# Filler matmuls on TensorE at the begin and at two norms, and ten bias rows in two groups of five

### What does this kernel compute?

```python
xn = rmsnorm(x, norm_mix_pre)
z = xn @ w_in                        # q, k, v, chunk, pool and gate columns
bias = tab[rel_bucket(dist)]         # 32 buckets x 10 heads, added to the logits
merged = sum(sigmoid(gate_b) * (mixer_b(z) @ p_b) for b in "abcd")
x = x + rmsnorm(merged @ w_o, norm_mix_post)
hn = rmsnorm(x, norm_ffn_pre)
f = (gelu(gate(conv(hn @ w_up))) * val(conv(hn @ w_up))) @ w_down
y = x + rmsnorm(f, norm_ffn_post)
```

### What was edited?

`keep_busy` multiplies the matrix of ones by the identity into a PSUM bank that nobody reads at that time. It is called ahead of the first transposes of x, between their groups, around the broadcast of the first norm, around that of the norm behind the mixer, and around that of the last norm. The bias rows are made in two groups of five, behind units 1 and 2, instead of groups of three, three and four behind units 1, 2 and 3; `urow` has six buffers instead of four, and ScalarE copies and stores the rows in groups of five, two and three.

```diff
+N_UROW = 6
-    urow = sb("urow", [P, 4, 384], F32, R_U)
+    urow = sb("urow", [P, N_UROW, 384], F32, R_U)
...
             for h in range(h0, h1):
                 e.wait_ge(pe.sem, pe.at(("urow", h)))
-                if h >= 4:
-                    e.wait_ge(u_stored[h % 4], 16 * (h // 4))
-                e.activation(urow[:, h % 4, :], ps[:, 4 + h % 3, 0:384], ACT.Copy)\
+                if h >= N_UROW:
+                    e.wait_ge(u_stored[h % N_UROW], 16 * (h // N_UROW))
+                e.activation(urow[:, h % N_UROW, :], ps[:, 4 + h % 3, 0:384], ACT.Copy)\
                     .then_inc(act.sem, act.step(("urow", h)))
...
         hi(unit_no(0, 8, 0, 3))
-        bias_rows(0, 3)
-        bias_rows(3, 6)
-        bias_rows(6, 9)
-        bias_rows(9, N_HEADS)
+        bias_rows(0, 5)
+        bias_rows(5, 7)
+        bias_rows(7, N_HEADS)
...
+        def keep_busy(bank, n):
+            for _ in range(n):
+                e.matmul(ps[:, bank, 0:P], ones[:, :], ident[:, :], start=True, stop=True)
+
         e.wait_ge(pool.sem, pool.at("ident"))
-
+        keep_busy(6, 8)
         e.wait_ge(landed["x"], 16)
         for c in range(KC):
             if c % 4 == 0:
+                if c:
+                    keep_busy(6, 2)
                 e.wait_ge(x_landed[c // 4], 16)
...
         turn(ps[:, 6, 0:72], nrow[:, :], 72).then_inc(pe.sem, pe.step("nrowT"))
+        keep_busy(5, 4)
         e.wait_ge(dve.sem, dve.at("x_diag"))
         e.matmul(ps[:, 7, 0:TOK], ones[:, :], stat[:, 1, :], start=True, stop=True)\
             .then_inc(pe.sem, pe.step("x_rstd"))
+        keep_busy(5, 10)
...
-            else:
-                if j == 1:
-                    e.wait_ge(dve.sem, dve.at("tabx"))
-                    e.wait_ge(dve.sem, dve.at("conv"))
-                bias_rows(3 * j - 3, 3 * j if j < 3 else N_HEADS)
+            elif j == 1:
+                e.wait_ge(dve.sem, dve.at("tabx"))
+                e.wait_ge(dve.sem, dve.at("conv"))
+                bias_rows(0, 5)
+            elif j == 2:
+                bias_rows(5, N_HEADS)
...
         e.wait_ge(m_copied, 16)
+        keep_busy(6, 8)
         e.wait_ge(dve.sem, dve.at(("mix_post", "diag")))
         e.matmul(ps[:, 7, 0:TOK], ones[:, :], stat[:, 1, :], start=True, stop=True)\
             .then_inc(pe.sem, pe.step(("mix_post", "rstd")))
+        keep_busy(6, 8)
...
+        keep_busy(5, 6)
         e.wait_ge(dve.sem, dve.at(("ffn_post", "diag")))
         e.matmul(ps[:, 6, 0:TOK], ones[:, :], stat[:, 1, :], start=True, stop=True)\
             .then_inc(pe.sem, pe.step(("ffn_post", "rstd")))
+        keep_busy(5, 16)
```

More of the change, by code:

```diff
@@ L302, in build @@
     x_landed = [sem(f"x_landed{q}") for q in range(4)]
-    u_stored = [sem(f"u_stored{s}") for s in range(4)]
+    u_stored = [sem(f"u_stored{s}") for s in range(N_UROW)]
     w_landed = [sem(f"w_landed{s}") for s in range(N_RAW)]
@@ L420, in _ @@
                 mix_group(i, h, i * 2 + (1 + h))
-        for s in range(4):
-            sp.wait_ge(u_stored[s], 16 * len(range(s, N_HEADS, 4)))
+        for s in range(N_UROW):
+            sp.wait_ge(u_stored[s], 16 * len(range(s, N_HEADS, N_UROW)))
         sp.dma_start(U[:, :, :], bass.AP(u_dram.ap().tensor, P - 1, [[383, P], [P * 384, N_HEADS], [1, 256]]))\
@@ L775, in bias_rows @@
                 e.wait_ge(act.sem, act.at(("urow", h)))
-                e.dma_start(u_dram.ap()[h], urow[:, h % 4, :]).then_inc(u_stored[h % 4], 16)
+                e.dma_start(u_dram.ap()[h], urow[:, h % N_UROW, :]).then_inc(u_stored[h % N_UROW], 16)
         def z_out(g, side, n, done):
```

### Where does the old version spend its time?

The page is one execution under the profiler, slowest core; times in us unless marked ns, Lnnn a source line. Parts: engine busy times, 40 slices in busy tenths (PEclk is TensorE's granted clock), DMA queues, the critical chain, the costliest instruction groups (busy, mean ns, idle before and its releaser), DMA issues.

```text
span 2072.9 us, 37596 instructions
## 1 busy us (share of the span) xinstructions
PE 1980.6 (96%) x15847; PEld 1906.7 (92%) x15847; DVE 1090.5 (53%) x1130; ACT 734.7 (35%) x631; POOL 76.7 (4%) x183
## 2 busy tenths in 40 slices
PE   7899996799999999999999889999999999999996
PEld 6899994599999999999999889999999999999996
DVE  5233334444444434444763566665675675575575
ACT  4333332334343433333334443333333333333332
POOL 0000002000000000000000011000000000000001
PEclk9999997799999999999999999999999999999997
DMA  7455522386677776666766434556666566666542
GB/s 264 145 169 168 187 82 74 91 281 199 217 223 247 251 226 220 223 200 213 261 237 190 136 122 163 164 170 215 214 210 207 202 210 213 209 211 217 192 157 62
DMA packets 187431, 396.13 MB, mean 191 GB/s; under 512 B 10745, under 2 KB 19985, under 8 KB 185786
## 3 DMA queue, kind: packets, MB, share of 16 engines
q1 hardware_dynamic: 182236, 359.38, 52.8%
q10 hardware_dynamic: 4567, 32.23, 3.8%
q0 software_dynamic: 528, 3.08, 0.5%
HBM read 374.87 MB, written 47.09 MB: 204 GB/s over the span
## 4 chain that ended last, share of the span: by engine, by line
PE 92%; DVE 5%; ACT 2%; issue 1%; DMA 0%; ACTq 0%; SPq 0%; DVEq 0%
PE ps L1682 27%; PE ps L1684 27%; PE ps L1683 27%; PE ps L1663 3%; DVE w_lo L1102 1%; PE ps L1939 1%; PE ps L1896 1%; PE ps L1902 1%; PE ps L1834 0%; ACT w_hi L729 0%; PE ps L1927 0%; DVE vn L1210 0%; DVE m_T L1645 0%; PE ps L1705 0%; ACT Lp L840 0%
## 5 line engine op out<-in xcount | busy, mean ns | idle before, releaser
L1682 PE MATMUL ps<-xn_hi,w_hi 128*128 128x288 f32 x3104 | 924.1, 298 | 23.5 <-DVE w_lo L1102 12.8
L1684 PE MATMUL ps<-xn_hi,w_lo 128*128 128x288 f32 x3104 | 919.0, 296 | 0.0
L1683 PE MATMUL ps<-xn_lo,w_hi 128*128 128x288 f32 x3104 | 917.5, 296 | 0.0
L1102 DVE TENSOR_TENSOR w_lo<-w_raw,w_hi 128x2048 fp32r<-128x2048 f32 (+1 forms) x272 | 614.2, 2259 | 538.7 <-ACT w_hi L729 538.5
L729 ACT ACTIVATE w_hi<-w_raw 128x2048 fp32r<-128x2048 f32 (+1 forms) x272 | 513.9, 1890 | 1017.5 <-PE ps L1684 1006.0
L1682 PEld LDWEIGHTS ps<-xn_hi,w_hi 128*128 128x128 f32 x3104 | 586.2, 189 | 33.6 <-issue 15.0
L1683 PEld LDWEIGHTS ps<-xn_lo,w_hi 128*128 128x128 f32 x3104 | 586.1, 189 | 0.0
L1684 PEld LDWEIGHTS ps<-xn_hi,w_lo 128*128 128x128 f32 x3104 | 585.8, 189 | 0.0
L1682 PE MATMUL ps<-act_hi,w_hi 128*128 128x288 f32 x704 | 207.9, 295 | 2.8 <-DVE act_lo L1557 2.8
L1684 PE MATMUL ps<-act_hi,w_lo 128*128 128x288 f32 x704 | 208.5, 296 | 0.0
L1683 PE MATMUL ps<-act_lo,w_hi 128*128 128x288 f32 x704 | 207.9, 295 | 0.0
(11 more groups left out here) (295 smaller groups left out, 1479.8 us busy)
## 6 DMA issues: line engine op xcount, KB each, us to landing
w_raw<-in_w_in SPq DMA_DIRECT2D x104, 1024.0 KB, 6.4
w_raw<-in_w_up SPq DMA_DIRECT2D x88, 1024.0 KB, 5.1
w_raw<-in_w_down SPq DMA_DIRECT2D x44, 1024.0 KB, 5.1
k_half<-in_cache_k SPq DMA_DIRECT2D x64, 256.0 KB, 3.5
v_half<-in_cache_v SPq DMA_DIRECT2D x64, 256.0 KB, 3.3
w_raw<-in_w_o SPq DMA_DIRECT2D x16, 1024.0 KB, 5.2
out<-in_cache_win ACTq DMA_DIRECT2D x32, 512.0 KB, 4.3
w<-in_cache_win SPq DMA_DIRECT2D x40, 256.0 KB, 4.7
```

The lines of the kernel that those rows point to most:

```text
L1102: e.tensor_tensor(w_lo[s][:, 0:k, 0:n], w_raw[slot][:, 0:k, 0:n], w_hi[s][:, 0:k, 0:n].bitcast(F32), ALU.subtract).then_inc(lo_ready, 1)
L1682: e.matmul(dst, w_hi[s][:, r, cols], x_hi[:, k0 + r, :], start=first and r == 0, stop=False)
L1683: e.matmul(dst, w_hi[s][:, r, cols], x_lo[:, k0 + r, :], start=False, stop=False)
L1684: mm = e.matmul(dst, w_lo[s][:, r, cols], x_hi[:, k0 + r, :], start=False, stop=last and r == k - 1)
```

### How fast was the old version?

| what | value |
|---|---|
| time, median of 3 runs (lowest, highest) | 2073.98 us (2072.82, 2075.06) |
| profiled execution: its own time, its span | 2074.67 us, 2072.9 us |
| TensorE matmul busy | 1980.6 us (96%) |
| VectorE busy | 1090.5 us (53%) |
| ScalarE busy | 734.7 us (35%) |
| TensorE's share of the chain that ended last | 92% |
| matmul records from 70 to 80 us, from 80 to 90 us | 66, 77 |

### What was predicted before the run?

Nearly the whole span was taken as TensorE's own matmuls, so only its idle or half-clock stretches could give time back: 7.5 + 0.5 + 0.5 + 2 = 10.5 us, making 2063.5 us, range 2059 to 2069 us.

### Faster or slower?

Change in run time: -0.24%.

The changed kernel takes 2070.68 us, the median of 20 runs, against 2073.75 us for the kernel before, measured beside it: 3.1 us less where 10.5 us were forecast, and above the range of 2059 to 2069 us. Over all runs, and not from the two medians, the ratio is 0.9976, 95% interval 0.9966 to 0.9987: the means, 2068.70 and 2073.61 us, lie 4.9 us apart, since the runs of the changed kernel are spread unevenly. The single runs are as telling as the median: those of the kernel before lie between 2072.02 and 2075.68 us, those of the changed kernel between 2059.56 and 2077.27 us.

The account below looks back on a forecast made before the run.

Parts of the forecast that it names:

- the price of the regrouping: First group grows to five rows, two waiting for banks; third unit starts near 46.5 us instead of 44.5 us.
- the gain in the last transposes: Closing transposes, 0.22 us each at half clock, take half: about 3.5 us less for the 32 after the last addition.
- Rows: First units: bias rows behind the third unit start the fifth 6 us earlier; with 1.4 us from the clock, 7.5 us.
- the full clock behind it: Between 70 and 80 us the clock dip goes with the idle time: 1.4 us gained.
- the strongest way to slower: Wait inside five rows drops the clock, third and fourth units at half clock, fillers outlast waits: 2079 us; slower 0.05.
- The begin: The very begin gains little, as VectorE and ScalarE pace the first units: 0 to 1 us.
- The warm start of the first units: Fillers at the very begin give the first units little, paced by VectorE and ScalarE: 0 to 1 us.
- The norm behind the mixer: Eight fillers at half clock just fill the 3.4 us wait; a warm start saves about 1 us, 0.5 in the sum.
- The last norm: Fillers lose 1.3 us ahead, closing transposes gain about 3.5 us: net 2 us gained.
- The loss ahead: At the last norm, six fillers at half clock take 2.6 us against a 1.3 us wait: 1.3 us lost.

Follow-up runs that it names:

- rows alone: The change with all filler matmuls left out, the two groups of five bias rows and six row buffers kept: 2069.27 us against 2073.07 us for the kernel before.
- late fillers alone: The change without all fillers up to the first norm, the two groups of five rows kept: 2070.56 us against 2074.06 us for the kernel before.
- begin fillers alone: The change without the fillers at the mixer's norm and last norm, groups of five rows kept: 2067.60 us against 2074.06 us for the kernel before.

### Why was the prediction too high, and where it was right?

The main cause: of what was forecast, only the regrouped bias rows gain reliably, and only about half as much as forecast. With every filler left out and the rows regrouped, the kernel took 2069.27 us against 2073.07 us, 3.8 us less; the whole change gained 3.1 us (2070.68 against 2073.75 us). The fillers together bring nothing that the median shows, and they make the time uncertain. Three terms of the sum failed: the price of the regrouping was put too low (3.1 us missing), the gain in the last transposes did not come (3.0 us missing at the last norm), and the delay by the fillers between the transposes of x was put at nothing (3.0 us missing in the profiled execution). By the means the whole change gained 4.9 us and the rows alone 3.5 us, but the intervals of the two ratios overlap (0.9966 to 0.9987, 0.9975 to 0.9993).

- **Rows: forecast 7.5 us, measured 4.4 us (from the end of the transposes of x, the turned x, to the GELU of z: 290.39 us with the rows alone, 294.75 us before).** The mechanism was right: the fifth unit no longer waits 6.3 us for its weights, and from 70 to 80 us TensorE issues 77 matmuls instead of 66. The price was undersized. The forecast had the wait inside the five rows delay the third unit by 2 us and leave the clock alone. With the rows alone the third unit came 3.2 us later, measured from the turned x (27.77 against 24.57 us), and the clock behind it was at half for a while: the third unit took 8.4 us instead of 6.6. Those 1.2 and 1.8 us are most of what is missing. So the fifth unit starts 2.4 us earlier (46.55 against 48.91 us from the turned x) and not 6; the full clock behind it brings another 2.0 us by the GELU, where 1.4 were forecast. The sentence on the strongest way to slower named this very fall of the clock, for two units; one unit suffered it in the traces of the whole change, of the rows alone and of the change without the pairs between the transposes, two in the traces with late fillers alone and begin fillers alone. With three rows and then seven the third unit kept full clock (6.6 us), but a wait of 1.05 us moved into the second group and the fourth unit lost the clock instead. That the wait is what drops the clock is not shown: a fall stood behind each such wait (0.43 to 1.71 us), but in two of the five traces with two groups of five it also fell in or right behind the second group, in which TensorE did not wait at all.

- **The begin: forecast 0 to 1 us gained, measured anything from 2.5 us lost to 4.2 us gained.** The forecast looked at the first units alone and counted no cost for the fillers between the transposes of x. TensorE is the pacing engine there: 48 transposes take 13.80 us without a break, so at half clock each pair adds some 0.96 us, and VectorE passes the delay on: its first multiplication by the norm starts at 25.69 instead of 22.91 us. If the opening fillers have raised the clock, the same twelve transposes take 2.2 us instead of 3.46. Four traces with the same code at the begin had x turned at 22.41, 21.37, 16.88 and 15.75 us; three without those fillers at 19.96, 19.34 and 19.46 us. That is 6.7 us of difference from this stretch alone. The change's 20 runs lie 17.7 us apart, eight of them from 2059.56 to 2066.03 us and twelve from 2069.35 us on; without the fillers at the begin the spread is 4.5 us (rows alone) and 5.3 us (rows with the late fillers). So much of the spread hangs on these fillers, but how the 17.7 us come about is not all traced: with them and without the late ones five runs lay only 6.3 us apart, and the kernel before itself lay 3.7 us apart in one series of 20 runs and 8.0 us in another of 35.

- **The warm start of the first units brought nothing, near the forecast.** The first unit's matmuls start every 0.13 us throughout, where the first half of them had started every 0.24 us, but VectorE's order is unchanged, and its subtraction for the fourth unit comes at 47.65 us against 44.86 us: 2.8 us later, by which the first norm is late as well.

- **The norm behind the mixer: forecast 0.5 us in the sum, about 1 us in the text, measured 0.2 us.** The wait was filled as forecast, 0.4 us instead of 3.4, and the fillers gain 1.7 us up to the first GELU of the feed-forward network (72.79 against 74.48 us from the last squares). Then 1.5 us go back: after the same 3.1 us wait for weights the clock falls in all five traces that have these fillers, and in none of the three that lack them. That it falls was measured; why the fillers should decide it was not settled.

- **The last norm: forecast 2 us gained, measured 1.0 us lost.** The loss ahead was right: 1.1 us, forecast 1.3; the six fillers took 2.9 us instead of the 2.6 of the estimate (from ScalarE's root to the first copy of y, 16.08 against 14.97 us). The gain was not: the forecast took it that the sixteen fillers keep the clock up until the last transposes. They raise it, and eight transposes behind them still run at full pace (four in 0.63 us); then TensorE waits 3.74 us for GpSimd's addition, the window from 2060 us on is at 0.50 again, and 40 transposes (the forecast counted 32) take 7.42 instead of 7.82 us. Only 0.4 us of the loss comes back up to the last copy of y, and the stores behind it take 0.3 us longer.

In the profiled execution of the whole change: 2.5 us lost before the turned x, 4.6 gained to the GELU, 0.2 gained at the mixer's norm, 1.0 lost at the last one with its stores, and 0.5 lost in pieces between; 0.8 us of the span remain (2072.9 less 2072.1), rounding aside.

Left open: begin fillers with the rows, without the late ones, had a median of 2067.60 us, 3 us below the whole change, where the late fillers cost 0.85 us by the stage times above (1.02 lost at the last norm less 0.17 gained at the mixer's). Five runs of a kernel that varies this much do not settle it.

### What carries over to other kernels?

Put fillers only where TensorE waits for someone else; before placing one, ask which engine ends last there, and for how long the wait lasts at the clock the filler itself will run at. At the last norm fillers that ended before the wait did left TensorE idle and the clock low all the same. When work is moved between units, count the buffers it needs: here a group larger than its three banks put a wait into the middle, and the unit behind it ran at half clock for a while as well.

### What did the runs show of the hardware that had not been expected?

Whether eight fillers raise the clock differs from run to run with the same code: they start at 1.60 us and take 3.8 us in each of the traces, and the twelve transposes that follow ran at 3.46 us in the trace of the whole change and at the pace of 2.2 us in the other four. The Trainium skill says on the page "TensorE: Matmul & The Clock Gate", section "What's actually happening", that the watch on activity runs free of the kernel's start, so that the point where the clock rises varies. The traces agree that it varies, with 6.7 us between the earliest and the latest turned x; no run here shows that this is the reason.

The 48 transposes of x in one piece did not raise the clock: they keep one pace over their 13.80 us, and the broadcast 1.1 us behind them takes 1.33 us in the kernel before, where it takes 0.75 us at full clock. But the transposes of y did raise it: in the kernel before they start every 0.21 us, and from 2066.7 us on, 5.1 us into an unbroken piece, every 0.11 us. The granted clock of the window agrees, 0.83 where the one ahead has 0.50:

```profile
2065.00:2070.00 5.00, 3.23 (x22) 2.56 (x20) 2.44 (x2) 2.04 (x2) 0.00 (x0) 0.83 0.84 346
```

What sets the two kinds apart was not settled. Once raised ahead of the transposes of x, the clock fell during them without pairs of fillers between (1.00, 0.65, 0.50 in successive windows); with the pairs it held in two executions (2.2 us a group throughout) and fell after the first group in one.

At the begin of a trace the granted clock is not to be trusted alone: it reads 1.00 from 10 to 25 us both before and after, while groups of transposes take 3.46 us instead of 2.2. The pace of the instructions tells the clock there.
